# Block 2's attention: single products between its chains, and the convolution's taps in twos

**Profiler page.** One profiled execution on the slowest core, in us unless ns is written; L12 is line 12 of the kernel. 1 busy time (PEld: TensorE's weight loads), 2 busy tenths in 40 slices (PEclk: granted clock), 3 DMA queues, 4 the chain that ended last, 5 costly groups with the idle time before them and its releaser, 6 DMA issues. The chain is left out here.

```text
span 1670.9 us, 31558 instructions
## 1 busy us (share of the span) xinstructions
PE 1568.5 (94%) x12768; PEld 1495.0 (89%) x12768; DVE 1149.1 (69%) x2178; ACT 821.1 (49%) x1493; POOL 57.4 (3%) x60
## 2 busy tenths in 40 slices
PE   5989998999998899999999989999999798999997
PEld 4878998999987888998999988899999788998997
DVE  5665456788535674467887676977877659777874
ACT  3533544565434434445555554464445654644453
POOL 1000001000000000010000110000000100000000
PEclk8987999999998989999999999999999999999999
DMA  9642455465564444454655543253345432543430
GB/s 396 248 151 111 194 194 185 152 228 202 190 265 167 163 176 173 182 202 145 228 208 184 193 172 134 102 194 134 127 177 177 152 126 102 183 146 129 175 127 25
DMA packets 42047, 288.87 MB, mean 173 GB/s; under 512 B 4624, under 2 KB 6672, under 8 KB 7472
## 3 DMA queue, kind: packets, MB, share of 16 engines
q1 hardware_dynamic: 38880, 280.83, 45.2%
q10 hardware_dynamic: 3024, 6.03, 1.0%
HBM read 284.75 MB, written 2.10 MB: 172 GB/s over the span
## 5 line engine op out<-in xcount | busy, mean ns | idle before, releaser
L1894 DVE TENSOR_TENSOR w_lo<-ring,w_hi 128x1024 fp32r<-128x1024 f32 x436 | 526.6, 1229 | 314.7 <-ACT w_hi L1562 313.4
L1269 PE MATMUL bank<-h_hi,w_hi 128*128 128x256 f32 x2256 | 642.1, 292 | 11.3 <-ACT h_hi L1627 7.4
L1270 PE MATMUL bank<-h_hi,w_lo 128*128 128x256 f32 x2256 | 631.8, 287 | 0.0
L1275 PE MATMUL bank<-h_lo,w_hi 128*128 128x256 f32 x2256 | 583.7, 287 | 0.0
L1562 ACT ACTIVATE w_hi<-ring 128x1024 fp32r<-128x1024 f32 x436 | 447.5, 1052 | 94.6 <-PE bank L1275 93.7
L1269 PEld LDWEIGHTS bank<-h_hi,w_hi 128*128 128x128 f32 x2256 | 443.1, 196 | 23.8 <-issue 20.3
L1270 PEld LDWEIGHTS bank<-h_hi,w_lo 128*128 128x128 f32 x2256 | 443.5, 197 | 0.5 <-issue 0.5
L1275 PEld LDWEIGHTS bank<-h_lo,w_hi 128*128 128x128 f32 x2256 | 414.2, 196 | 0.2
L1269 PE MATMUL bank<-a_hi,w_hi 128*128 128x256 f32 x352 | 99.8, 284 | 0.0
L1270 PE MATMUL bank<-a_hi,w_lo 128*128 128x256 f32 x352 | 98.7, 280 | 0.0
L1275 PE MATMUL bank<-a_lo,w_hi 128*128 128x256 f32 x352 | 98.6, 280 | 0.0
(11 more groups left out here) (334 smaller groups left out, 2407.2 us busy)
## 6 DMA issues: line engine op xcount, KB each, us to landing
ring<-weights SPq DMA_DIRECT2D x266, 1024.0 KB, 4.9
pos_bias<-scratch ACTq DMA_DIRECT2D x4, 512.0 KB, 5.9
x<-x_t ACTq DMA_DIRECT2D x1, 1024.0 KB, 6.1
scratch<-line ACTq DMA_DIRECT2D x1, 1024.0 KB, 8.8
mem_x<-mem_t ACTq DMA_DIRECT2D x1, 1024.0 KB, 6.4
out_t<-x SPq DMA_DIRECT2D x2, 512.0 KB, 2.7
co<-const SPq DMA_DIRECT2D x1, 462.0 KB, 6.5
levels_f<-levels ACTq DMA_DIRECT2D x1, 448.0 KB, 11.2
```

Of the source, the lines that this page charges most:

```text
L1269: pe.matmul(to, WH[:, b % SPLIT, o, :], hi[:, k, :], start=(i == 0), stop=False)
L1270: pe.matmul(to, WL[:, b % SPLIT, o, :], hi[:, k, :], start=False, stop=False)
L1275: last = pe.matmul(to, WH[:, b % SPLIT, o, :], lo[:, k, :], start=False, stop=(i == n - 1))
L1894: ve.tensor_tensor(WL[:, b % SPLIT], ring_half(b), WH[:, b % SPLIT].bitcast(F32), ALU.subtract).then_inc(w_lo_v, 1)
```

**Old kernel.**

| | before |
|---|---|
| median of three runs | 1663.98 us |
| profiled execution, its own time | 1672.67 us |
| its span | 1670.9 us |
| TensorE busy (PE) | 1568.5 us, 94% |
| VectorE busy (DVE) | 1149.1 us, 69% |
| ScalarE busy (ACT) | 821.1 us, 49% |
| mean granted TensorE clock | 0.961 |

**Reference program.**

```python
h = rmsnorm(x, norm_pre[l])
(hq, hf_f, hf_b, hi, hz, ca, cb, cz, sb, sc, sv, sz,
 aq, ak, av, az, mq, mz) = split_cols(h @ w_in[l])           # 256 columns each, ak and av 128
y_hg = hgrn2_branch(hq, hf_f, hf_b, hi, hz, lower_bounds[l], hg_onorm[l])  # a gated scan, both ways
y_cf = conformer_branch(ca, cb, cz, conf_dw_w[l], ...)       # u = ca * sigmoid(cb); depthwise convolution, 31 taps
y_sc = short_conv_branch(sb, sc, sv, sz, sc_w[l])            # sb * conv(sc * sv, 3 taps) * silu(sz)
y_at = window_attention(aq, ak, av, attn_sink[l], pos_bias) * silu(az)
y_mem = memory_cross_attention(mq, mem_kv) * silu(mz)
merged = sum of sigmoid(h @ w_gate[l, n]) * (y_n @ w_branch[l, n]) over the five branches
x = x + rmsnorm(merged @ w_out[l], norm_post[l])
```

**Change tried.** The plan of block 2's layers is reordered, and the order in which the weights are fetched follows it. The first group of interleaved products is three (`mq` twice and `ca`), not two. `conv(n)` now does any number of taps; the taps stand in threes ahead of the products `ak` and `av`, then in twos ahead of single products placed between the steps of the attention, and the last eight after the last window output. The four forget-gate products (`hff`, `hfb`) move into the attention; two of them followed it and two followed the attention's gates before. `hgf` comes ahead of two of the gate products, and `cfin` after the value product. Four tiles get other addresses, since their lifetimes change. The products, taps and attention operations themselves are the same.

```diff
@@ -546,69 +546,92 @@
             norm("gain", x_after, src="x", l=l)
         def in_tiles(c, n=2):
             return [tile_cols("w_in_2", l, [(OFF2[c] + P * j, P)]) for j in range(n)]
-        ak_tiles = [tile_cols("w_in_2", l, [(OFF2["ak"] + DH * j, DH)] * 2) for j in range(2)]
         by_name = [("mq", in_tiles("mq")), ("ca", in_tiles("ca")), ("cb", in_tiles("cb")), ("aq", in_tiles("aq")),
-                   ("ak", ak_tiles), ("av", in_tiles("av", 1))]
-        by_name += [(c, in_tiles(c)) for c in ("sb", "sc", "sv", "mz", "sz", "hff", "az")]
+                   ("ak", [tile_cols("w_in_2", l, [(OFF2["ak"] + DH * j, DH)] * 2) for j in range(2)]),
+                   ("av", in_tiles("av", 1))]
+        by_name += [(c, in_tiles(c)) for c in ("sb", "sc", "hff", "sv")]
+        by_name += [("hfb0", in_tiles("hfb")[:1]), ("mz", in_tiles("mz")), ("hfb1", in_tiles("hfb")[1:])]
+        by_name += [(c, in_tiles(c)) for c in ("sz", "az")]
         made_tiles = p.matrix([tile for _, tiles in by_name for tile in tiles])
         t = {}
         for c, tiles in by_name:
             t[c], made_tiles = made_tiles[:len(tiles)], made_tiles[len(tiles):]
-        taps = [(k, min(k + 3, CONF_K)) for k in range(0, CONF_K, 3)]
-
-        def conv(n=1):
-            for _ in range(min(n, len(taps))):
-                k0, k1 = taps.pop(0)
-                p.add("cconv", l=l, k0=k0, k1=k1)
-
-        def filled(f):
-            def both():
-                conv()
-                f()
-            return both
-        mq = [st.ps for st in p.together([fm("p2", t["mq"][j], what="mq", j=j, l=l, src="h") for j in range(2)])]
+        taps = list(range(CONF_K))
+
+        def conv(n):
+            k0 = taps[0]
+            k1 = min(k0 + n, CONF_K)
+            del taps[:k1 - k0]
+            p.add("cconv", l=l, k0=k0, k1=k1)
+
+        def p2(c, j):
+            return fm("p2", t[c][j], what=c, j=j, l=l, src="h")
+        firsts = p.together([p2("mq", 0), p2("mq", 1), p2("ca", 0)])
+        mq, cau = [st.ps for st in firsts[:2]], [firsts[2].ps]
         a0 = att("mem", l, 0, 4, S, 0, mq + kv_taken[l], kv_taken[l])
-        cau = [fm("p2", t["ca"][j], what="ca", j=j, l=l, src="h").ps for j in range(2)]
+        cau.append(p2("ca", 1).ps)
         for j in range(2):
             fm("cb", t["cb"][j], j=j, l=l, a=cau[j])
-        aq = [fm("p2", t["aq"][j], what="aq", j=j, l=l, src="h").ps for j in range(2)]
+        aq = [p2("aq", 0).ps]
         a1 = att("mem", l, 1, 4, S, 1, mq, [])
-        conv()
-        ak = [fm("p2", t["ak"][j], what="ak", j=j, l=l, src="h").ps for j in range(2)]
+        aq.append(p2("aq", 1).ps)
+        conv(3)
+        ak = [p2("ak", 0).ps]
+        conv(3)
+        ak.append(p2("ak", 1).ps)
+        conv(3)
         av = token_tiles(t["av"], 1, what="av", l=l, src="h")
-        conv()
-        scs = []
-        fills = [filled(lambda c=c, j=j: scs.append(fm("p2", t[c][j], what=c, j=j, l=l, src="h")))
-                 for c in ("sb", "sc") for j in range(2)]
-        att_out(a0, fills[:2])
+        scu, sbu, svu, hf = [], [], [], []
+
+        def sb(j):
+            if j == 0:
+                conv(2)
+            sbu.append(p2("sb", j).ps)
+
+        def last_of_a1(j):
+            if j == 0:
+                conv(2)
+                scu.append(p2("sc", 1).ps)
+            else:
+                hf.append(fm("hf", t["hff"][0], dir=0, j=0, l=l).ps)
+
+        def sv(j):
+            if j == 0:
+                conv(2)
+            svu.append(fm("sv", t["sv"][j], j=j, l=l, after=[scu[j]]).ps)
+        att_out(a0, [lambda j=j: sb(j) for j in range(2)])
         w0 = att("win", l, 0, 4, S, 0, aq + ak, av)
-        conv()
+        conv(2)
+        scu.append(p2("sc", 0).ps)
         o0 = att_turn(a0, 0)
-        att_out(a1, fills[2:])
+        att_out(a1, [lambda j=j: last_of_a1(j) for j in range(2)])
         w1 = att("win", l, 1, 4, S, 1, aq, av)
-        conv()
+        conv(2)
+        hf.append(fm("hf", t["hff"][1], dir=0, j=1, l=l).ps)
         o1 = att_turn(a1, 0)
-        scu, sbu = scs[2:], scs[:2]
-        svu = []
-        att_out(w0, [filled(lambda j=j: svu.append(fm("sv", t["sv"][j], j=j, l=l, after=[scu[j].ps]).ps))
-                     for j in range(2)])
-        p.add("sconv", l=l, after=svu + [u.ps for u in sbu])
-        z("mem", l, t["mz"], [(o0, o1)] * 2, 0.5)
+        att_out(w0, [lambda j=j: sv(j) for j in range(2)])
+        conv(2)
+        hf.append(fm("hf", t["hfb0"][0], dir=1, j=0, l=l).ps)
         q0 = att_turn(w0, 0)
-        conv()
-        att_out(w1, [lambda: z("sc", l, t["sz"], [()] * 2, 0.5)])
-        hf = [fm("hf", t["hff"][j], dir=0, j=j, l=l).ps for j in range(2)]
+        p.add("sconv", l=l, after=svu + sbu)
+        att_out(w1, [lambda: z("mem", l, t["mz"], [(o0, o1)] * 2, 0.5)])
+        conv(2)
+        hf.append(fm("hf", t["hfb1"][0], dir=1, j=1, l=l).ps)
         q1 = att_turn(w1, 0)
+        p.add("hgf", l=l, after=hf)
+        z("sc", l, t["sz"], [()] * 2, 0.5)
+        conv(3)
         z("at", l, t["az"], [(q0, q1)] * 2, 0.5)
         zend(l)
-        hg = [tile_cols("w_in_2", l, [(OFF2[c] + P * j, P)]) for c in ("hfb", "hq", "hi") for j in range(2)]
+        hg = [tile_cols("w_in_2", l, [(OFF2[c] + P * j, P)]) for c in ("hq", "hi") for j in range(2)]
         u = p.matrix(hg)
-        hf += [fm("hf", u[j], dir=1, j=j, l=l).ps for j in range(2)]
-        p.add("hgf", l=l, after=hf)
+        hq = [fm("p2", u[0], what="hq", j=0, l=l, src="h").ps]
+        p.add("hgscan", l=l)
+        hq.append(fm("p2", u[1], what="hq", j=1, l=l, src="h").ps)
+        conv(3)
+        hv = token_tiles(u[2:4], 2, what="hv", l=l, src="h")
+        conv(3)
         p.add("cfin", l=l)
-        hq = [fm("p2", u[2 + j], what="hq", j=j, l=l, src="h").ps for j in range(2)]
-        p.add("hgscan", l=l)
-        hv = token_tiles(u[4:6], 2, what="hv", l=l, src="h")
         sc_taken = []
 
         def hgs(v):
@@ -990,14 +1013,14 @@
         PT2 = place("probs_t2", [P, 2, 512], 44032)
         rsqm = place("rsq_mem", [P, S], 57344)
         posb = place("pos_bias", [P, NT, 4, S], 48128)
-        ypre = {"mem": place("y_mem", [P, 2, S], 56320), "at": place("y_at", [P, 2, S], 58368)}
+        ypre = {"mem": place("y_mem", [P, 2, S], 20480), "at": place("y_at", [P, 2, S], 22528)}
         hq = place("hg_q", [P, 2, S], 34816)
         hk = place("hg_k", [P, 2, 2, S], 36864)
         hv = place("hg_v", [P, NT, BW], 40960)
         hc = place("hg_cum", [P, 2, 2, 258], 43008)
         SC = place("hg_near", [P, 2, 2, 2, P], 47136)
         SX = place("hg_far", [P, 2, 2, 2, P], 51232)
-        EX = place("hg_exp", [P, 2, 2, S], 55328)
+        EX = place("hg_exp", [P, 2, 2, S], 56320)
         upad = place("conf_in", [P, 2, 288], 64768)
         cacc = place("conf_acc", [P, 2, S], 67072)
         cth = place("conf_tanh", [P, 2, S], 69120)
```

**Predicted.** VectorE, working in order, was taken as the limit in block 2's attention, with TensorE waiting. Gains of 8.5 us from waits, 1.5 us from the clock and 0.5 us from a third product sum to 10.5 us: 1653.5 us, between 1645 and 1661.

**After the run.** Slower: a run takes 0.57% more time than it did.

The changed kernel takes 1674.19 us in the median of 13 runs (1667.09 to 1678.25), the kernel before 1662.95 us in the median of 13 (1661.52 to 1670.84): a ratio of 1.0057, with a 95% interval of 1.0045 to 1.0070. It is slower by some 9.5 us (0.0057 x 1663; the two medians lie 11.2 us apart), where 10.5 us less had been forecast.

What follows compares the result with a forecast made beforehand.

Steps and rivals of the forecast that it cites:

- VectorE limits the attention, and TensorE waits there for two short operations: Block 2's attention: VectorE, busy 9.0 to 9.7 of 10 us, makes TensorE wait for copied turned probabilities and normalised output.
- Four fifths of 10.7 us come back: Block 2's attention, both layers: of TensorE's 10.7 us standing still, 8.5 us was to be won back.
- Taps that follow the attention leave the stretch that VectorE limits: Block 2's attention: some eleven taps per layer, 10 us, leave it, so VectorE's work there falls below TensorE's.
- The way to the other side: Behind the attention: eight late taps, 7.6 us per layer, delay low-half weight splits; TensorE waits 15 us, about 1669 us; slower 0.07.
- The clock: Two attention stretches at clock 0.83 and 0.88 cost about 1.7 and 1.2 us; shorter waits return half, 1.5 us.
- The single products between the chains: Block 2's attention: with four forget-gate products, they give TensorE work of 2.9 us each where it waited.
- the third product interleaved at the start: Start of each layer of block 2: a third interleaved product may give half a microsecond.

**Why the prediction was wrong.**

**The main cause.** The change is slower because five of the convolution's 31 taps were put on VectorE between the gated scan and the first differences made from it, in each layer. They take 4.1 us there (2.46 and 1.67 us), and the first gate products, which interleave with the scan's scores, wait for tiles that come later by it: 0.6 us for a copy and 2.4 us for the scan's factors, in both layers. Behind the longer wait TensorE ran at half its clock for 7 us in three of four cases. With these five taps alone put back into the attention both waits were gone and the kernel took 1656.72 us against 1664.06 us for the kernel before, a ratio of 0.9958, where the changed kernel stands at 1.0057.

**VectorE limits the attention, and TensorE waits there for two short operations: right as a reading, wrong as to what would end it.** VectorE's busy time fell from 9.0 to 9.7 of 10 us to 6.0 to 7.3, and the waits for the normalised output, 3.1 us in the first layer, disappeared. But the taps that left are not what ended them. With the eight late taps kept in the attention and the products in the new order, VectorE was at 7.6 to 8.8 of 10 us, these waits were gone just the same, and TensorE waited 4.2 us, as in the changed kernel. With the taps alone moved and the products in the old order, VectorE was at 7.0 to 8.0, and 2.8 us of these waits stayed. In the new order a single product stands between VectorE's division and the transposition that needs it; this product, and not a shorter queue on VectorE, covers the wait.

**Four fifths of 10.7 us come back: too large.** TensorE's waits in the attention fell from 6.8 to 4.2 us in the first layer and from 6.1 to 4.2 us in the second. That is 4.5 us, not 8.5, and in the new order the late taps have no part in it. The taps were also taken as longer than they are: a tap on both halves was put at 0.95 us, twice the mean of one instruction, but six of them in a row take 2.46 us, 0.82 us for a tap, so that the eleven taps moved are 9.0 us and not 10. What stayed are three waits of 1.1 to 1.5 us for the copy of the turned probabilities, one in each of the first three attention outputs; they were 4.2 us also with the eight late taps kept in the attention, and 1.9 us with the taps alone moved, so they hang on the order of transposes and products and not on the late taps.

**Taps that follow the attention leave the stretch that VectorE limits: this is the step that failed.** VectorE's work behind the attention is awaited too. It goes on to the scan, its cumulative sums and the factors of the scores, and TensorE asks for these at a fixed place in the gate products. VectorE was at 9.7 and 9.9 of 10 us from 1100 to 1120 us after the change, and at 6.4 and 8.7 before. That it was full is not the harm: with the five taps put back it was at 9.7 and 10.0 from 1090 to 1110 us, and neither wait showed. The order in its queue is: five taps stood ahead of the first differences. The scan's first differences came 9.3 us after the first gate product's activation, and 5.4 us after it before (1118.0 less 1108.7, and 1116.8 less 1111.4). The time won in the attention brought TensorE to that place sooner, and the taps brought VectorE there later. The prediction compared the engines' work inside the attention and took what left it as a gain there and as free behind it; it was neither.

**The way to the other side.** The prediction had named late taps as the strongest way to a slower kernel, with a chance of 0.07 and 1669 us. The direction was right and the consumer was not: no wait for the low halves of the weights showed in these gate products, it was the scan's tiles that came late. Its size was another: it had TensorE wait for all 15 us of the late taps, and the waits measured are 3.0 us in each layer. The chance was too small for a mechanism that follows from seeing which step stands behind the moved work.

**The clock.** Forecast was 1.5 us back, from shorter waits in the attention. The two stretches at half the clock in the attention did go; they had cost 1.7 us each. But behind the new waits TensorE ran 7 us at a mean clock of 0.52 or 0.53, in three of the four cases that two profiles hold, at about 3.4 us each (0.48 of 7 us). Summed over block 2, without the stretch behind TensorE's last matmul, the lower clock cost 17.1 and 13.7 us in two profiles of the kernel before and 18.8 and 22.2 us in two of the changed one. The mean rises by 5.1 us, while the idle time of TensorE stays where it was (36.3 and 37.5 us before, 38.2 and 36.4 us after). So the waits moved, and the place to which they moved cost more through the clock: 3.4 and 6.8 us in the two profiles, against 3.4 in the attention before. The rest of the rise, 3.4 us in the mean, lies at other places of block 2, where such stretches come and go between profiles. The timed runs show the clock too: their mean was 0.963 for the changed kernel and 0.969 with the five taps put back, which is some 10 of the 16.5 us (0.0099 x 1663) between the two. The Trainium skill, "TensorE: Matmul & The Clock Gate", section "Part 1: The HAM clock gate", has the array's clock set by how busy it has been, 1.2 GHz when it was idle and 2.4 GHz when busy, and says that where the change falls differs between runs; the traces agree, as the same wait of 2.4 us in the second layer was followed by 1.00 in one profile and by 0.53 in the other.

**The single products between the chains: right in kind.** With the eight late taps kept in the attention and the rest as in the change, the kernel took 1658.23 us, a ratio of 0.9968. The new order of the steps is then a gain of 0.3%, the taps' places alone are worth nothing measurable (0.9992, with an interval from 0.9971 to 1.0014), and the two together are a loss, which adding up the two would not have shown. TensorE's idle time does not tell the two kernels with late taps apart (38.2 us in block 2 with the taps alone moved, 38.2 and 36.4 us in the changed one); the clock does, at 13.7 us lost against 18.8 and 22.2. The gate function ahead of two gate products is no cause: with it moved back the kernel still took 1670.55 us, a ratio of 1.0045. What the third product interleaved at the start is worth no run shows by itself; the wait behind it went from 1.8 and 1.7 us in the two layers to 1.6 in both.

**What stays open.** From the end of block 1 the changed kernel's two profiles are 5.5 us longer than the two of the kernel before (704.0 against 698.5), and the timed ratio says 9.5 us. The rest is not located. Block 1, which the change does not touch, ended anywhere from 961.7 to 971.7 us in eight profiles, in no order that follows the kernels, and its scatter is larger than that rest. Most of this scatter is the clock: by the granted clock of the traces, its lower level cost 36.4 to 44.8 us in block 1, and without that block 1 ends between 925.3 and 928.0 us in all eight. Why a slow stretch follows one wait and not another, no run shows.

**What to carry to other kernels.**

Work that is taken off a saturated in-order engine has to be followed to the next thing that waits for that engine: here five taps of 0.8 us each, moved out of the attention, stood ahead of the scan's tiles, for which TensorE was already due. Moving filler to the front of a chain's consumer is only free if the engine is idle there on its way to the next due tile, and winning time on the other engine makes that tile due sooner. The Trainium skill, "Perfetto Trace Analysis", section "Optimization Strategy", says that the most contended engine can change from one regime of a kernel to the next and that its gaps are to be read in the regime of interest; the traces agree: after the change VectorE was at 9.7 to 9.9 of 10 us from 1090 to 1120 us, behind the attention that was being tuned, where it had been at 6.4 to 8.7, and TensorE's new gap of 2.4 us came there. A full engine is a place to look, though, and no verdict: with the five taps put back VectorE was as full, and TensorE did not wait.

**What the runs showed of the hardware.**

A single wait of 2.4 us on TensorE was followed by some 7 us at half the clock in three of four cases: 31 or 32 matmuls in 7 us, where the fourth had 56 for the same work. Such a wait thus cost 5.8 us and not 2.4 us, and whether it did differed between two executions of the same program. Unexpected, too, was that identical instructions in block 1 ended up to 10 us apart from run to run, as much as the change's whole effect; 8.4 us of that are the difference in time lost to the lower clock (36.4 and 44.8 us).
